# A third slot for q and k, and 38 instead of 36 blocks among the Strassen projections

### What does this kernel compute?

```python
def first_block(x, norm_gain, w_in, b_merge, ...):
    h = rms_norm(x, norm_gain)
    proj = jnp.einsum('bsd,dc->bsc', h, w_in)            # ten splits of 1024 columns
    (sb_q, sb_k, sb_v, sb_g, r_q, r_k, r_v, r_g, m_sb, m_ret) = jnp.split(proj, SPLIT_POINTS, axis=-1)
    qa, ka = ...                                         # 8 heads of 128, rms_norm of each
    out_a = merge_heads(stick_breaking_attention(qa, ka, va)) * jax.nn.silu(sb_g)
    qb, kb = rotary(...), rotary(...)
    out_b = ...chunkwise_retention(qb, kb, vb)... * jax.nn.silu(r_g)
    p_a = jnp.einsum('bsw,wd->bsd', out_a, w_branch_sb)
    p_b = jnp.einsum('bsw,wd->bsd', out_b, w_branch_ret)
    merged = jax.nn.sigmoid(m_sb + b_merge[0]) * p_a + jax.nn.sigmoid(m_ret + b_merge[1]) * p_b
    x = x + jnp.einsum('bsd,de->bse', merged, w_out)
    return x

# stick_breaking_attention, a block of 128 queries at a time:
#   z = q k^T / sqrt(d);  w[t, s] = sigmoid(z[t, s]) * prod_{s<j<t} (1 - sigmoid(z[t, j]))  for s < t;  out = w v
```

### What does the change do?

The q and k of a head lie in one of three slots, taken in turn by the eight heads; the third is in the last two rows of the tile of attended values, which only the last pair writes. The inputs of the first head of a pair are loaded when the pair before begins, those of the second head after the last scores of the first head of the pair before. One more block of each merge gate becomes a Strassen projection. The filler of attention is one plain block and one output (of four) of the covering block: 24 matmuls in each of the first three pairs, 48 in the last. The covering stage makes the three other outputs of one block. The order of loads, splits and stores follows. The core of the diff:

```diff
+    HEAD_QK = [(Q[:, 0, :], K[:, 0, :]), (Q[:, 1, :], K[:, 1, :]), (OUT[:, 6, :], OUT[:, 7, :])]
...
-        NPROJ = 36
+        NPROJ = 38
         NHID = 15
-        SB_GATE, SB_MERGE = 30, 34
+        SB_GATE, SB_MERGE = 31, 35
...
-        FILL_PASSES = (14, 2, 2, 2, 2, 2, 4, 2, 2, 3, 2, 3, 2, 2, 2, 2)
+        FILL_PASSES = [(6, 1, 1, 1, 1, 1, 2, 1, 1, 2, 1, 1, 1, 2, 1, 1)] * 3 + [(6, 2, 2, 2, 2, 2, 2, 2, 2, 2, 0, 2, 2, 2, 2, 4)]
...
-        L1, COVER, B1, B2, L5 = 0, 2, 4, 8, 12
+        L1, COVER, B1, B2, L5 = 0, 1, 2, 6, 10
...
             def attention_inputs(i, c):
                 e = v_in if c else qk_in
-                sp.dma_start(Q[:, c, :], proj_d[i].rearrange("p (c t) -> p c t", c=2)[:, c, :]).then_inc(e, 16)
-                sp.dma_start(K[:, c, :], proj_d[i + 4].rearrange("p (c t) -> p c t", c=2)[:, c, :]).then_inc(e, 16)
+                q, k = HEAD_QK[(2 * i + c) % 3]
+                sp.dma_start(q, proj_d[i].rearrange("p (c t) -> p c t", c=2)[:, c, :]).then_inc(e, 16)
+                sp.dma_start(k, proj_d[i + 4].rearrange("p (c t) -> p c t", c=2)[:, c, :]).then_inc(e, 16)
...
-            load_block(sp, L1, 0, w1_d[:, :, 8, 2 * BC:3 * BC])
+            load_block(sp, L1, 0, w1_d[:, :, 8, 3 * BC:4 * BC])
             sp.wait_ge(product_done, 7 * (NPROJ - 1) + 5)
             attention_values(0)
-            load_block(sp, L1 + 1, 1, w1_d[:, :, 8, 3 * BC:4 * BC])
+            load_block(sp, COVER, 1, w1_d[:, :, 9, 3 * BC:4 * BC])
+            sp.wait_ge(product_done, 7 * (NPROJ - 1) + 7)
+            attention_inputs(1, 0)
             for i in range(1, 4):
                 sp.wait_ge(z_done, 16 * i - 1)
-                attention_inputs(i, 0)
-                sp.wait_ge(z_done, 16 * i)
                 attention_inputs(i, 1)
                 sp.wait_ge(pv_done, 8 * i)
                 attention_values(i)
-            for s in range(2):
-                load_block(sp, COVER + s, s, w1_d[:, :, 9, (2 + s) * BC:(3 + s) * BC])
+                if i < 3:
+                    sp.wait_ge(z_done, 16 * i)
+                    attention_inputs(i + 1, 0)
...
             act.wait_ge(gated, 4 * 4 + 4)
-            split_hi(act, COVER + 1, 1)
             for k in range(KT):
                 act.activation(S_hi[:, k, :], OUT[:, k, :], ACT.Copy).then_inc(s_hi, 1)
             gate_from_store(0, 0, 1)
-            for s in range(2):
-                for j in range(4):
-                    act.wait_ge(gp_done, done(COVER + s, j))
-                    act.wait_ge(pa_stored[j % 2], 16 * (4 + 2 * s + j // 2))
-                    act.activation(stage[j % 2][:, :], bank[j], ACT.Sigmoid, bias=merge_bias(1, 2 + s, j)).then_inc(kept[j], 1)
-                split_hi(act, B1 + s, s)
+            for v, j in enumerate(COVER_ORDER):
+                act.wait_ge(gp_done, done(COVER, v))
+                act.wait_ge(pa_stored[j % 2], 16 * (2 + v // 2))
+                act.activation(stage[j % 2][:, :], bank[j], ACT.Sigmoid, bias=merge_bias(1, 3, j)).then_inc(kept[j], 1)
+                if v == 1:
+                    split_hi(act, B1, 0)
+            split_hi(act, B1 + 1, 1)
...
-            split_lo(dve, COVER + 1, 1)
             branch_low(0, range(KT))
             split_lo(dve, B1, 0)
...
                 def scores(S):
                     c, qt = step(S % 16)
                     w = step_w(S % 16)
+                    q, k = HEAD_QK[(2 * (i + S // 16) + c) % 3]
...
-                        pe.matmul(z, Q[:, c, qt * P:(qt + 1) * P], K[:, c, h:e], start=True, stop=(e < w))
+                        pe.matmul(z, q[:, qt * P:(qt + 1) * P], k[:, h:e], start=True, stop=(e < w))
...
                 def filler(first, upto):
 
                     for m in range(first, upto):
-                        ct, r = divmod(m, PASSES)
-                        th = i % 2
+                        s, r = divmod(m, PASSES)
+                        th, ct = (1, 1) if s else divmod(i, 2)
...
-                    first, upto = fill_upto[S - 1] if S else 0, fill_upto[S]
-                    early = first if S - 1 in fill_after or S == 15 else min(first + 3, upto)
+                    first, upto = fill_upto[i][S - 1] if S else 0, fill_upto[i][S]
+                    early = first if S - 1 in fill_after[i] or S == 15 and i < 3 else min(first + 3, upto)
...
+                if i == 3:
+                    filler(fill_upto[3][15], 2 * PASSES - 6)
+                    weigh(3, 7)
+                    filler(2 * PASSES - 6, 2 * PASSES)
 
             for i in range(4):
-                sb_pair(i, L1 + i // 2)
-            weigh(3, 7)
-            pe.wait_ge(g_raw, 2 * 4)
-
-            gemm(pe, COVER, 0, A_hi, A_lo, False)
-            gemm(pe, COVER + 1, 1, A_hi, A_lo, False)
+                sb_pair(i, L1)
+
+            gemm(pe, COVER, 1, A_hi, A_lo, False, outputs=(0, 1, 2))
             pe.wait_ge(s_lo, KT)
```

More of the change, by code:

```diff
@@ L274, in build @@
         x1_d = nc.dram_tensor("x1_saved", (SEQ, DM), f32, kind="Internal").ap()
-        ms_d = nc.dram_tensor("merge_gate_sb", (P, KT // 2, SEQ), f32, kind="Internal").ap()
-        mr_d = nc.dram_tensor("merge_gate_ret", (P, KT // 2, SEQ), f32, kind="Internal").ap()
+        ms_d = nc.dram_tensor("merge_gate_sb", (P, 2, SEQ), f32, kind="Internal").ap()
+        mr_d = nc.dram_tensor("merge_gate_ret", (P, 2, SEQ), f32, kind="Internal").ap()
         CREDIT = 8
@@ L303, in build @@
         PASSES = 3 * KT
-        FILL_PASSES = (14, 2, 2, 2, 2, 2, 4, 2, 2, 3, 2, 3, 2, 2, 2, 2)
-        fill_upto = [sum(FILL_PASSES[:S + 1]) for S in range(16)]
-        fill_after = {S: upto // PASSES - 1 for S, upto in enumerate(fill_upto) if upto % PASSES == 0}
+        FILL_PASSES = [(6, 1, 1, 1, 1, 1, 2, 1, 1, 2, 1, 1, 1, 2, 1, 1)] * 3 + [(6, 2, 2, 2, 2, 2, 2, 2, 2, 2, 0, 2, 2, 2, 2, 4)]
+        fill_upto = [[sum(passes[:S + 1]) for S in range(16)] for passes in FILL_PASSES]
+        fill_after = [{S: upto // PASSES - 1 for S, upto in enumerate(fill_upto[i]) if upto == PASSES and FILL_PASSES[i][S]} for i in range(4)]
+        COVER_ORDER = (3, 0, 1, 2)
         mix_upto = ([PASSES * (v + 1) // 2 for v in range(8)], [2 * PASSES - (-2 * PASSES * v // 7) for v in range(8)])
@@ L670, in build @@
         x1_saved, meta_in, tables_in = sem("x1_saved"), sem("meta_in"), sem("tables_in")
-        L1, COVER, B1, B2, L5 = 0, 2, 4, 8, 12
-        L6, L7, L8 = 16, 26, 30
+        L1, COVER, B1, B2, L5 = 0, 1, 2, 6, 10
+        L6, L7, L8 = 14, 24, 28
         late_gain = sem("late_gain_in")
@@ L726, in proj_kind @@
         def proj_kind(n):
-            return "plain" if n == 0 else "norm" if n < 9 else "turn" if n < 13 or 20 <= n < 24 else "plain" if n < 26 else "silu" if n < 34 else "sigmoid"
+            return "plain" if n == 0 else "norm" if n < 9 else "turn" if n < 13 or 20 <= n < 24 else "plain" if n < 27 else "silu" if n < 35 else "sigmoid"
         def content(n):
-            return 12 if n == 0 else n - 1 if n < 13 else n if n < 24 else n + 10 if n < 26 else n - 2 if n < 30 else n if n < 34 else n - 6
+            return 12 if n == 0 else n - 1 if n < 13 else n if n < 24 else n + 11 if n < 27 else n - 3 if n < 31 else n if n < 35 else n - 7
         def proj_column(n):
@@ L780, in build @@
         LAST_ROWS = (4, 5, 6, 7, 0, 1, 2, 3)
-        HID0, HSUM0 = 32 + 4 * (F0 - 25), 32
+        HID0, HSUM0 = 32 + 4 * (F0 - 26), 32
         def hidden_tile(n, j):
@@ L794, in form_stored @@
             if name == "a11":
-                return (pa_stored[0], 16 * 8 + two) if b % 2 else (c_stored[0], 16 * 28 + two)
+                return (pa_stored[0], 16 * 4 + two) if b % 2 else (c_stored[0], 16 * 30 + two)
             if name == "a22":
-                return c_stored[1], 16 * 28 + 16 * (b + 1)
+                return c_stored[1], 16 * 30 + 16 * (b + 1)
             if name in ("a12", "s3"):
-                return c_stored[(2 if name == "a12" else 4) + n % 2], 16 * 14 + two
+                return c_stored[(2 if name == "a12" else 4) + n % 2], 16 * 15 + two
             q = ("s1", "s2", "s4").index(name)
@@ L891, in _ @@
                 attention_values(i)
-            for s in range(2):
-                load_block(sp, COVER + s, s, w1_d[:, :, 9, (2 + s) * BC:(3 + s) * BC])
+                if i < 3:
+                    sp.wait_ge(z_done, 16 * i)
+                    attention_inputs(i + 1, 0)
             wbs_d = w_branch_sb[0].rearrange("(k p) c -> p k c", p=P)
             wbr_d = w_branch_ret[0].rearrange("(k p) c -> p k c", p=P)
+            load_block(sp, B1, 0, wbs_d[:, :, 0:BC])
             def head_inputs(h):
@@ L920, in _ @@
                 sp.dma_start(decay[h][:, :], tab["decay"][h]).then_inc(const_in, 16)
-            load_block(sp, B1, 0, wbs_d[:, :, 0:BC])
             load_block(sp, B1 + 1, 1, wbs_d[:, :, BC:2 * BC])
@@ L1072, in _ @@
                     else:
-                        pool.wait_ge(first_ok, 32 + 4 * (n - 26) + j + 1)
+                        pool.wait_ge(first_ok, 32 + 4 * (n - 27) + j + 1)
```

(69 more changed lines are left out.)

### What does the profiler show before the change?

One profiled execution on the slowest core, in us unless ns is written; L12 is line 12 of the kernel. 1 busy time (PEld: TensorE's weight loads), 2 busy tenths in 40 slices (PEclk: granted clock), 3 DMA queues, 4 the chain that ended last, 5 costly groups with the idle time before them and its releaser, 6 DMA issues.

```text
span 2463.3 us, 30625 instructions
## 1 busy us (share of the span) xinstructions
PE 2409.8 (98%) x12042; PEld 1975.3 (80%) x12042; DVE 1640.9 (67%) x2145; ACT 1013.4 (41%) x1719; POOL 230.2 (9%) x384
## 2 busy tenths in 40 slices
PE   6999999999999999999999999999999999999998
PEld 5888888888887667889888876887788888888887
DVE  7887556556656777377752556157657777789889
ACT  6565322323334444323422337234545444443334
POOL 0011111111110000100001003000001121100000
PEclk9999999999999999999999999999999999999999
DMA  4222233333333221635133410110333444674433
GB/s 146 93 98 101 95 123 109 103 103 107 107 119 134 91 81 66 249 128 189 37 101 133 129 43 9 46 35 18 94 137 123 143 152 154 228 270 153 154 121 120
DMA packets 141753, 285.90 MB, mean 116 GB/s; under 512 B 18333, under 2 KB 91738, under 8 KB 134826
## 3 DMA queue, kind: packets, MB, share of 16 engines
q1 hardware_dynamic: 109370, 175.54, 21.6%
q0 software_dynamic: 32240, 108.41, 12.4%
HBM read 200.02 MB, written 83.89 MB: 115 GB/s over the span
## 4 chain that ended last, share of the span: by engine, by line
PE 90%; DVE 5%; ACT 1%; DMA 1%; DVEq 1%; issue 1%; SPq 0%; ACTq 0%
PE ps L2755 38%; PE ps L618 12%; PE ps L3426 10%; PE ps L3009 6%; PE ps L2810 3%; PE ps L2828 2%; PE ps L612 2%; PE ps L3316 2%; PE ps L2853 2%; PE ps L2839 1%; PE ps L3301 1%; PE ps L2924 1%; PE ps L2939 1%; PE ps L2994 1%; DMA k<-projections 1%
## 5 line engine op out<-in xcount | busy, mean ns | idle before, releaser
L1941 DVE TENSOR_TENSOR proj_out<-ps,proj_out 128x512 f32<-128x512 f32 x334 | 223.5, 687 | 252.0 <-PE ps L2755 238.5
L2755 PE MATMUL ps<-a_hi,pw_hi 128*128 128x512 f32 x600 | 234.9, 391 | 0.0
L2755 PE MATMUL ps<-a_lo,pw_hi 128*128 128x512 f32 x600 | 233.6, 389 | 0.0
L2755 PE MATMUL ps<-t_hi,pw_hi 128*128 128x512 f32 x560 | 219.7, 392 | 0.0
L2755 PE MATMUL ps<-t_lo,pw_hi 128*128 128x512 f32 x560 | 217.9, 389 | 0.0
L2755 PE MATMUL ps<-a_hi,pw_lo 128*128 128x512 f32 x400 | 155.8, 390 | 0.0
L2755 PEld LDWEIGHTS ps<-a_lo,pw_hi 128*128 128x128 f32 x600 | 112.7, 188 | 23.1
L2755 PEld LDWEIGHTS ps<-a_hi,pw_hi 128*128 128x128 f32 x600 | 112.7, 188 | 22.9
L1880 DVE TENSOR_TENSOR pw_lo<-pw_raw,pw_hi 128x512 fp32r<-128x512 f32 x200 | 128.7, 686 | 0.1
L1237 ACT ACTIVATE pw_hi<-pw_raw 128x512 fp32r<-128x512 f32 x150 | 83.6, 621 | 107.6 <-DMA pw_raw<-in_w_in 61.8
L2755 PEld LDWEIGHTS ps<-t_hi,pw_hi 128*128 128x128 f32 x560 | 105.1, 188 | 21.7 <-issue 0.4
(11 more groups left out here) (518 smaller groups left out, 6197.3 us busy)
## 6 DMA issues: line engine op xcount, KB each, us to landing
pw_raw<-in_w_in SPq DMA_DIRECT2D x36, 1024.0 KB, 6.0
projections<-proj_out POOLq DMA_DIRECT2D x112, 256.0 KB, 3.1
hidden_raw<-hidden_forms SPq DMA_DIRECT2D x28, 1024.0 KB, 4.8
pw_raw<-in_w_ff SPq DMA_DIRECT2D x16, 1024.0 KB, 6.5
w_quarter<-in_w_ff SPq DMA_DIRECT2D x16, 1024.0 KB, 6.9
hidden_forms<-proj_out POOLq DMA_DIRECT2D x56, 256.0 KB, 3.6
hidden_forms<-nb POOLq DMA_DIRECT2D x56, 256.0 KB, 3.4
w_raw<-in_w_in SPq DMA_DIRECT2D x10, 1024.0 KB, 5.3
```

The source lines that it names most:

```text
L1941: return dve.tensor_tensor(out_ap(n, j), product_bank(n, o), src, ALU.add)
L2755: last = pe.matmul(product_bank(n, o), w, a[:, k0 + k, t], start=(k == 0 and g == 0), stop=(k == 3 and g == 2))
```

### How fast was the old version?

| | |
|---|---|
| median of 3 runs | 2464.02 us (2463.16 to 2464.12) |
| profiled execution, its own time | 2465.04 us |
| its span in the profile | 2463.3 us |
| PE (TensorE) busy | 2409.8 us (98%) |
| DVE (VectorE) busy | 1640.9 us (67%) |
| ACT (ScalarE) busy | 1013.4 us (41%) |
| chain that ended last, by engine | PE 90%, DVE 5%, ACT 1%, DMA 1%, DVEq 1% |
| stretch of the projections | about 70 to 753 us |
| stretch of attention | 753 to 984 us |

### What happened to the run time?

Run time stayed within half a per cent, up by 0.24%.

The kernel after takes 2470.20 us (median of 9 runs, 2468.84 to 2472.22) against 2464.02 us before (9 runs). The ratio is 1.0024, with a 95% interval of 1.0014 to 1.0035: about 6 us slower, where 10 us faster was forecast.

A forecast was written before the change was run, and what follows sets the result against it. The prediction took TensorE to set the time around the change. Its terms, 38.1 - 27.3 - 16.4 - 10 + 6, summed to about -10 us, giving 2454 us, between 2446 and 2464 us.

The forecast's parts named there:

- Two projections cost 38.1 us, all on the path: Projections: two blocks become Strassen projections, 2 x 84 matmuls at 0.2267 us each, adding 38.1 us on the path.
- The covering stage saves 27.3 us: Covering stage: falls from 192 matmuls to 72, so 120 x 0.2272 us, or 27.3 us, is removed.
- The background matmuls are worth 16.4 us: Attention: background matmuls fall from 192 to 120, saving 16.4 us if TensorE still sets the pace there.
- 6 us for the order of the steps: Attention: 6 us lost where TensorE has only one background matmul a step to bridge the wait for the weights.
- VectorE's limit at 177 us: Attention: VectorE could not finish it much under 177 us, judged by its 34.5 and 19.6 us waits for TensorE.
- about 205 us: Attention: the length the prediction asked for, above VectorE's limit of 177 us.
- The third slot and the filled end of the last pair bring 10 us: Attention: earlier loads of k (8.7 us of TensorE idle) and background matmuls ending the last pair take 10 us off.
- The covering stage should still just hide the splits behind it: Covering stage: though only some 16 us long now, it should still just hide the splits; no cost was counted.
- The way to slower that the prediction named: Attention: VectorE's chain sets the pace, none of 16.4 us and half of 10 come back, 2470 us; slower had chance 0.12.

### Why was the prediction wrong?

**The main cause.** Moving gate blocks out of attention's background added work at full price and took work away that was worth less than half of what it lasts. The two more Strassen projections cost 38.1 us. The covering stage gave 27.2 us back. The 72 background matmuls that left attention would be 16.4 us at 0.2272 us each, but with the blocks moved and q and k left in two slots attention fell by 7.1 us only, and the whole kernel was 12.3 us slower than before (ratio 1.0050; every ratio here is to the kernel before, run beside it, and the kernel after has 1.0024). Much of that work had stood where TensorE waits for VectorE: with it gone, TensorE's idle time in attention grew by 9.9 us. What sets the pace now is shown from both sides in the kernel after: leaving out 66 of the 72 that were left in the first three pairs (15.0 us of TensorE's work) shortened attention by 0.4 us, while leaving out VectorE's gating at the ends of three pairs (7.2 us of its work) shortened it, and the kernel, by 6.2 us (ratio 0.9999). With 24 background matmuls a pair, the chain through VectorE sets the pace, not the count of matmuls.

Point by point:

- Two projections cost 38.1 us, all on the path: right. Attention begins 38.13 us later.
- The covering stage saves 27.3 us: right, 27.21 us.
- The background matmuls are worth 16.4 us, less 6 us for the order of the steps: this is the step that failed first; together with the filled end of the last pair the change of the blocks gave 7.1 us in attention. I took the 34.5 and 19.6 us that VectorE waits for TensorE as room, put VectorE's limit at 177 us and so held about 205 us to be safe. But VectorE's idle time is no slack: at the end of a pair it waits for TensorE's weighing (3.75 us in one case), then does scan, weights, gating and copy in a fixed order, and TensorE waits for that copy. Busy 168.00 us of 218.42 us, it is still the link that sets the time. TensorE's idle time in attention rose from 15.8 to 20.1 us although the waits for k went; 3.25 us of the 20.1 are the wait at the start of attention for a store that the third slot's early loads held up (0.60 us at the same place with the blocks moved but q and k in two slots).
- The third slot and the filled end of the last pair bring 10 us: too much. The slot by itself brought 5.9 us (ratio 0.9976), since VectorE was close behind the load: the 8.7 us for k went, and the wait of the turned weights for VectorE rose from 5.4 to 10.3 us. What it did bring came in part from the clock, as the same matmuls took 3.7 us less busy time. In the kernel after, its early loads also met the last store of the projections, as said in the point before. The filled end was not measured by itself. Together these two points were to give -20.4 us in attention; it was -13.3 us.
- The covering stage should still just hide the splits behind it, so that the branch blocks lose nothing: this step failed too. The split of the first block missed by 1.2 us, and the stage hid more than splits. Constants, tables and heads for retention were loading behind it too; in the 25 us that follow it after the change the DMA engines are nearly all busy (a share of 0.95 and more in every piece of 4 to 6 us). The decay tables landed 22.1 us after its end (12.8 us before), of which 8.9 us (1.9 before) passed before their last load was issued. VectorE stood 21.2 us for them with the split of the next weights behind the wait, and TensorE lost 2.6 us to that and more to slow matmuls. The branch blocks took 5.6 us longer. With VectorE's wait for the tables moved behind the split of the second block's weights, the branch blocks took 2.5 us less (ratio of the kernel 1.0014, not clearly apart from 1.0024); the lateness of the third block's weights took over, with 1.6 us. What made the loads late is in part argued: no run took the loads apart.

The sum thus is 38.1 - 27.2 - 13.3 + 5.6, or +3.2 us, and with 1.1 us in the rest of the span the 4.4 us between the two profiled executions. The medians differ by 6.2 us; the profiled executions do not show where the last 2 us lie. The way to slower that the prediction named, VectorE setting the pace of attention at 2470 us, is what happened in kind; its number fits partly by luck, since some of the 16.4 us did come back and the branch blocks, which it left out, took 5.6 us.

### What carries over to other kernels?

A matmul that fills a wait costs less than it lasts; before moving such work to a place where it is paid in full, price it by leaving it out (here 15.0 us of matmuls were worth 0.4 us). A busy share of 77% does not show that an engine has room: where two engines wait for each other in turn, follow one turn of the loop in order of time and count only what stands outside it. And a stage that is shortened must be checked for everything that hid behind it, loads for later stages and waits placed early in an in-order engine included.

### What did the runs show of the hardware?

TensorE can fall to the lower of its two clock levels after quite short waits. It waited 2.61 us for a split, and its next matmuls of 512 columns started 0.43 us apart (1.2 GHz) instead of 0.23 us (2.4 GHz): seven starts took 3.08 us where they take 1.59 at 0.227 us each, about 1.5 us more on top of the wait. It does not fall each time. In the kernel after, a wait of 2.00 us at the end of the first pair was followed by seven transposes in 1.75 us, and one of 2.03 us at the same place of the second pair by seven in 0.98 us (granted clock 0.83 in the ten us around the first, 1.00 around the second). So an idle microsecond at the end of a pair can cost more than itself: without the background matmuls attention had a granted clock of 0.96, in the kernel after 0.98, with the third slot alone 0.99. The Trainium skill, "TensorE: Matmul & The Clock Gate", "Wait — 56ns, not 53.3ns?", states start-to-start times of 426.7 ns at the low and 215.7 ns at the high level for 512 columns; the first agrees with the 0.43 us here, the second is somewhat under the 0.227 us that this kernel's matmuls take, each of which has a weight load of its own.

Transfers that run at the same time crowd each other. With the covering stage 27 us shorter, the same tables, heads and weights met in a stretch in which the DMA engines moved up to 422 GB/s at a share of about 1.0, and a table of 64 KB landed 13.24 us after its issue. At the start of attention a store that GpSimd issued took 6.00 us to land beside two loads that SyncE had issued just before, and at most 3.5 us in the kernel without these loads. The Trainium skill, "DMA: Bandwidth & Descriptors", "Issuing engines are not separate DMA queues", says that DMAs run on the same 16 engines whichever engine starts them; the trace agrees with that, with 6.00 us against at most 3.5 for the store.
